# The second pair of key pages, scored behind the turn and the first half-slab

## The chip, the core and the metric

The kernel runs on one core of a Trainium2 chip. The metric is the device time of one execution in microseconds (us). The core has five engines with instruction streams of their own that meet only at semaphores: TensorE (PE in the profile; PEld is its weight load), VectorE (DVE), ScalarE (ACT), GpSimd (POOL) and SyncE (SP), which here issues nearly all DMA transfers. Each stream runs in order: an instruction that waits holds up everything behind it on its engine.

## What is computed

One decoder layer for 256 prompt tokens and 8 samples of 8 new tokens, all in float32: a half-step SwiGLU FFN; a combined projection w_in to queries, keys, values and a convolution input; 8 heads of differential attention with a linear distance bias; a causal depthwise convolution with 31 taps, gated, normalized per group; one output projection; a second FFN; a gated per-layer embedding; a final norm. For the samples, attention runs over 2048 cached keys in 16 pages that a page table names, and over the new keys:

```python
s_past = jnp.einsum('bqhmd,bkhmd->bhmqk', q, k_past)
s_new = jnp.einsum('bqhmd,bkhmd->bhmqk', q, k_new)
sc = jnp.concatenate([s_past, s_new], axis=-1) * scale
w = diff_weights(sc + alibi_bias(qpos, kpos)[None, :, None], lam)   # softmax of map 0 - lam * softmax of map 1
out = einsum(w[..., :p], v_past) + einsum(w[..., p:], v_new)
```

## The kernel before

All activations are held as [128 features, tokens], 320 tokens wide. Weights come in slabs of 128 x 2048 values (1 MB). Each float32 product is made of three matmuls of rounded parts: ACT rounds a slab to its high part (`w_hi`, in halves `wh_hi`), DVE subtracts for the low part (`w_lo`, `wh_lo`), and PE multiplies high by high, high by low and low by high.

The middle stage does the rest of w_in, the sample attention and the convolution together. The loop that the change touches runs over `it` = 2 to 7 and over four quarters `q`, 24 quarters in all. In quarter (`it`, `q`) PE does four kinds of work:

- `score(it, q)` (L1789): scores of sample `it` against 4 of its 16 key pages. They come as two pairs; a pair is one ring slot and eight matmuls, and increments `k_used`, which frees its slot.
- `turn` (L1811) and `weigh` (L1833) for the sample before, `b = it - 1`: transposing a quarter of its exponentials, then multiplying them with its value pages, also in two pairs.
- one slab of w_in in two halves (`conv_half`, 24 matmuls each), in two quarters of three: `position(it, q)` gives the convolution channel `c` and `r`, 0, 1 or 2. With `r` 0 and 1 there is a slab, with `r` 2 none.
- small matmuls for a prompt head (`head_scores`, `head_turn`, `head_values`, `head_sum`) and for the norm of a convolution channel (`conv_mean`, `conv_var`). `combine` finishes a sample at q = 0, `score_new` scores the new keys at q = 3.

Key pages, value pages and slabs of this stage share a ring of five slots, in the order of the list `ORDER` (made by `ring_order`, L101); SP walks the list and waits in `slot_free` until the instruction that used the slot's last content has run. In a quarter the order is key pair, key pair, a slab (in two quarters of three), value pair, value pair. For example, a value pair that follows a slab in its slot waits for DVE's `wl_done` (`half_low`).

DVE's order in a quarter is written out by hand (the loop behind `for it in range(2, NB)` on the vector engine). `read_scores` (L1252; its instructions have L1257) adds the bias, takes the maxima and moves the scores from PSUM to `S`. It waits twice:

```python
dve.wait_ge(k_used, KV_SLOTS * b + 2 * q + 2)
if b:
    dve.wait_ge(turned, 10 * (b - 1) + TURN_AT[q] + 2)
```

that is, for both key pairs and for the turn of the sample before, whose exponentials it overwrites. Behind it in an `r` 0 quarter with `q` above 0 come the two `half_low` (L1244), taps of the convolution (L1344), `head_read` (L1379 to L1383), at q = 3 the sums and maxima of a sample (L1286 to L1279), then `read_value` (L1311), which empties the PSUM bank that the next slab is multiplied into: `conv_half` waits for it by `d_read`. In an `r` 1 quarter taps, the same sums at q = 3, and `read_gate` (L1315) come behind it. The gate's sigmoid then stands on ACT ahead of `out_read` (L807), which makes the `O_n` that `combine` (L1867) multiplies. `score` of the next quarter waits for `s_read`, which `read_scores` increments.

Of the kernel before, what the change touches and what calls it, by code (L numbers as in the profile page):

```python
# [92 lines left out]
def slabs_at(it, q):  # L93

    if it < 2:
        return (8 * it + 2 * q, 8 * it + 2 * q + 1)
    c, r = divmod(4 * (it - 2) + q, PERIOD)
    return (16 + 2 * c + r,) if c < 8 and r < 2 else ()
# [28 lines left out]
def hymba_step(nc, x_t, slabs_ffn1, slabs_in, slabs_out, slabs_ffn2, slabs_ple, k_pool, v_pool, pages,  # L127
               state_ext, p_t, vecs, dw, lams, y_t, k_t, v_tok, conv_p, conv_s):
    ctx = ExitStack()
    with ctx:  # L130
# [267 lines left out]
        def position(it, q):  # L398
            return divmod(4 * (it - 2) + q, PERIOD)
# [1267 lines left out]
        def _(pe):  # L1667
# [77 lines left out]
            def arrived(what):  # L1745
                slot, full = ring_full(what)
                for e in range(2):
                    pe.wait_ge(ring_in[slot][e], full)
                return pages_of(slot)
# [21 lines left out]
            def conv_half(n):  # L1771
                if n % 2 == 0:
                    c = (n // 2 - 2 * HEADS) // 2
                    pe.wait_ge(d_read, n // 2)
                    if c >= 2:
                        pe.wait_ge(ln_log, c - 1)
                half_of(n, D_BANK[:, 0:NTOK])
# [8 lines left out]
                    e = nc.tensor.transpose(H_BANK[:, P * a:P * a + P], tmp[j % 2][:, t0:t0 + P], ident[:, :])  # L1786
                e.then_inc(v_turned, 1)

            def score(b, q):  # L1789

                if q == 0:
                    pe.wait_ge(qb_ready, 2 * b + 2)
                if b or q:
                    pe.wait_ge(s_read, 10 * b + 2 * q)
                for e2 in range(2):
                    keys = arrived(("K", KV_SLOTS * b + 2 * q + e2))
                    for half in range(2):
                        for j in range(4):
                            e = mm(K_BANK[half][32 * j:32 * j + 32, 256 * e2:256 * e2 + 256],
                                   Qb[b % 2][:, 4 * half + j, :], keys[:, :, 4 * half + j, :], start=True, stop=True)  # L1800
                    e.then_inc(k_used, 1)

            def score_new(b):
                pe.wait_ge(s_read, 10 * b + 8)
                for half in range(2):
                    for j in range(4):
                        e = mm(K_BANK[half][32 * j:32 * j + 32, 0:N_KEYS], Qb[b % 2][:, 4 * half + j, :],
                               kT[:, 4 * half + j, SEQ:NTOK], start=True, stop=True)
                e.then_inc(new_scored, 1)

            def turn(b, g):  # L1811

                for half in range(2):
                    n = 10 * b + TURN_AT[g] + half
                    pe.wait_ge(exped, n + 1)
                    if g == 0 and half and b:
                        pe.wait_ge(o_done, b)
                    if n >= 2:
                        pe.wait_ge(et_done, n - 1)
                    if g == "new":  # L1820
                        e = nc.tensor.transpose(T_BANK[half][:, 0:P], S[:, half, KCOLS - P:KCOLS], ident[:, :])
                    else:
                        for i in range(4):
                            at = 512 * g + P * i
                            e = nc.tensor.transpose(T_BANK[half][:, P * i:P * i + P], S[:, half, at:at + P],
                                                    ident[:, :])
                    e.then_inc(turned, 1)
# [22 lines left out]
            def weigh_new(b):  # L1850
                pe.wait_ge(et_done, 10 * b + TURN_AT["new"] + 2)
                pe.wait_ge(vtok_done, HEADS)
                for half in range(2):
                    for j in range(4):
                        head = 4 * half + j
                        mm(o_part(b, half, j), ET_new[P - N_KEYS:P, half, 32 * j:32 * j + 32],
                           vtok[P - N_KEYS:P, 2, P * head:P * head + P], start=False, stop=False,
                           skip_group_check=True)

            def combine(b):  # L1860

                pe.wait_ge(o_read, 2 * b + 2)
                pe.wait_ge(et_done, 10 * b + 10)
                if b == 0:
                    pe.wait_ge(cchain, 19)
                for half in range(2):
                    e = mm(T_BANK[1][:, 32 * half:32 * half + 32], O_n[:, half, :],  # L1867
                           comb[:, :, :].rearrange("p j q -> p (j q)"), start=True, stop=True)
                e.then_inc(comb_mm, 1)

            def head_scores(hd):
                if hd == 0:
                    pe.wait_ge(vtok_done, HEADS)
                else:
                    pe.wait_ge(sub_log, hd)
                    pe.wait_ge(h_o, hd)
                for m, out in enumerate((G_BANK, H_BANK)):
                    rows = slice(QD * m, QD * m + QD)
                    for cols, keys_n, qs in ((0, P, 0), (P, 2 * P, P)):
                        e = mm(out[:, cols:cols + keys_n], qT[rows, hd, qs:qs + P], kT[rows, hd, 0:keys_n],  # L1880
                               start=True, stop=True)
                e.then_inc(h_scored, 1)

            def head_turn(hd):
                pe.wait_ge(h_w, hd + 1)
                for i in range(3):
                    e = nc.tensor.transpose(G_BANK[:, P * i:P * i + P], S_p[:, 0, P * i:P * i + P], ident[:, :])
                e.then_inc(h_turned, 1)

            def head_values(hd):  # L1890
                pe.wait_ge(h_wT, hd + 1)
                v = [vtok[:, t, P * hd:P * hd + P] for t in range(2)]
                mm(H_BANK[:, 0:P], v[0], wT_p[:, 0:P], start=True, stop=True)
                mm(H_BANK[:, P:2 * P], v[0], wT_p[:, P:2 * P], start=True, stop=False)
                mm(H_BANK[:, P:2 * P], v[1], wT_p[:, 2 * P:3 * P], start=False, stop=True).then_inc(h_pv, 1)
# [5 lines left out]
            def conv_mean(c):  # L1901
                pe.wait_ge(tapped, TAP_STEPS * c + TAP_STEPS)
                if c == 7:
                    pe.wait_ge(s_rest, TAPS - POOL_TAPS + 1)
                else:
                    pe.wait_ge(s_tapped, TAPS * c + TAPS)
                pe.wait_ge(d_read, min(2 * HEADS + 2 * (c + 2), N_WIN))
                if c:
                    pe.wait_ge(ln_log, c)
                mm(D_BANK[:, 0:NTOK], ones[:, :], y_c[:, :], start=True, stop=True).then_inc(mean_mm, 1)  # L1910
# [38 lines left out]
            for it in range(2, NB):  # L1949
                b = it - 1  # L1950
                for q in range(GROUPS):
                    c, r = position(it, q)
                    halves = [2 * k + e for k in slabs_at(it, q) for e in range(2)]
                    halves = halves or [None, None]
                    score(it, q)
                    if r == 2 and 0 <= c - 1 < 8:
                        conv_mean(c - 1)
                    if q:
                        turn(b, q)
                    if halves[0] is not None:  # L1960
                        conv_half(halves[0])
                    if q == 0:
                        if b:
                            combine(b - 1)
                        turn(b, q)
                    if r == 0 and c < 8:
                        head_scores(c)
                    if r == 2 and c < 8:
                        head_values(c)
                    if halves[1] is not None:  # L1970
                        conv_half(halves[1])
                    if q == GROUPS - 1 and r < 2:
                        score_new(it)
                    if r == 1 and c < 8:
                        head_turn(c)
                    weigh(b, q)
                    if q == GROUPS - 1 and r == 2:
                        score_new(it)
                    if q == 1:
                        turn(b, "new")  # L1980
                    if q == 2:
                        weigh_new(b)
                    if r == 2 and 0 <= c - 1 < 8:
                        conv_var(c - 1)
                    if r == 2 and c < 8:
                        head_sum(c)
            b = NB - 1
# [164 lines left out]
```

## Time and profile before

| | before |
|---|---|
| median of 3 runs | 2710.55 us (2706.17 to 2710.88) |
| the profiled execution | 2701.93 us, span 2700.1 us |
| PE busy | 2613.1 us, 97% of the span |
| DVE busy | 1494.6 us, 55% |
| ACT busy | 948.9 us, 35% |
| POOL busy | 354.4 us, 13% |
| DMA over the span | 506.42 MB, 188 GB/s on average, up to 384 GB/s in a slice of 67.5 us |
| granted TensorE clock, mean | 0.989 of full speed |

Busy time is the union of the instructions of an engine. Matmuls of PE overlap, so the mean duration of one is longer than its step to the next. The profile is that of one execution; its own time differs from the median of the runs, and durations are to be read against the former.

### The profile page before, as it was taken

What the parts mean: (1) busy time and instruction counts of PE and PEld (TensorE: products, weight loads), DVE (VectorE), ACT (ScalarE), POOL (GpSimd) and SP (SyncE); (2) the same over time, 40 slices, a digit from 0 to 9 for tenths busy, and PEclk for the clock granted to TensorE, in tenths of its full rate; (3) what the DMA queues carried; (4) which work ended last, traced back from release to release, by engine and by line L of the source; (5) the groups of instructions that cost most, each with busy time, mean ns of one, the idle gap of its engine ahead of it and who ended that gap; (6) DMA issues with size and microseconds to landing.
All of it is one profiled execution on the core that took longest, in us unless ns stands there. A gap on an engine that the chain in (4) does not pass through costs nothing. (4 is left out here: it accounts for less than half of the span.)

```text
span 2700.1 us, 49981 instructions
## 1 busy us (share of the span) xinstructions
PE 2613.1 (97%) x20082; PEld 2544.9 (94%) x20082; DVE 1494.6 (55%) x2092; ACT 948.9 (35%) x1097; POOL 354.4 (13%) x614
## 2 busy tenths in 40 slices
PE   7999999999999999998888899999999999999997
PEld 7999999999999999977777799999999999999997
DVE  5555555555555554357787545555555555555654
ACT  5222222222222342445556443222222222222443
POOL 2000000000000120036786110000000000000323
PEclk9999999999999999999999999999999999999999
DMA  5444444344444457899999644444444444444342
GB/s 232 156 141 155 149 146 153 142 155 146 149 151 144 144 186 260 325 367 372 377 384 356 246 154 153 144 156 141 154 149 146 153 142 155 146 150 150 138 149 85
DMA packets 93411, 506.42 MB, mean 188 GB/s; under 512 B 10545, under 2 KB 10546, under 8 KB 53618
## 3 DMA queue, kind: packets, MB, share of 16 engines
q1 hardware_dynamic: 92162, 496.59, 50.6%
q0 software_dynamic: 1136, 8.32, 0.9%
q8 instruction: 71, 1.16, 0.2%
q14 instruction: 42, 0.34, 0.0%
HBM read 495.63 MB, written 9.23 MB: 187 GB/s over the span
## 5 line engine op out<-in xcount | busy, mean ns | idle before, releaser
L1672 PE MATMUL bank<-x_hi,w_hi 128*128 128x320 f32 x3456 | 1073.4, 311 | 26.0 <-DVE w_lo L1092 11.0
L1673 PE MATMUL bank<-x_lo,w_hi 128*128 128x320 f32 x3456 | 1070.4, 310 | 0.0
L1674 PE MATMUL bank<-x_hi,w_lo 128*128 128x320 f32 x3456 | 1070.3, 310 | 0.0
L1083 DVE TENSOR_TENSOR w_lo<-raw,w_hi 128x2048 fp32r<-128x2048 f32 x301 | 689.2, 2290 | 300.4 <-ACT w_hi L659 281.2
L659 ACT CAST w_hi<-raw 128x2048 fp32r<-128x2048 f32 x286 | 544.4, 1904 | 799.2 <-PE bank L1674 797.3
L1672 PEld LDWEIGHTS bank<-x_hi,w_hi 128*128 128x128 f32 x3456 | 651.0, 188 | 28.9 <-issue 14.8
L1673 PEld LDWEIGHTS bank<-x_lo,w_hi 128*128 128x128 f32 x3456 | 651.2, 188 | 0.5 <-issue 0.2
L1674 PEld LDWEIGHTS bank<-x_hi,w_lo 128*128 128x128 f32 x3456 | 651.0, 188 | 0.0
L1672 PE MATMUL bank<-mid_hi,w_hi 128*128 128x320 f32 x1408 | 435.3, 309 | 1.0 <-DVE w_lo L1083 1.0
L1674 PE MATMUL bank<-mid_hi,w_lo 128*128 128x320 f32 x1408 | 435.1, 309 | 0.0
L1673 PE MATMUL bank<-mid_lo,w_hi 128*128 128x320 f32 x1408 | 435.1, 309 | 0.0
L1156 DVE SCALAR_TENSOR_TENSOR h<-bank,h 128x320 f32<-128x320 f32 x352 | 148.0, 482 | 223.2 <-PE bank L1674 223.2
L1672 PEld LDWEIGHTS bank<-mid_hi,w_hi 128*128 128x128 f32 x1408 | 264.3, 188 | 1.5 <-issue 1.5
L1673 PEld LDWEIGHTS bank<-mid_lo,w_hi 128*128 128x128 f32 x1408 | 264.3, 188 | 0.0
L1674 PEld LDWEIGHTS bank<-mid_hi,w_lo 128*128 128x128 f32 x1408 | 264.3, 188 | 0.0
L530 POOL COPY ssq<-tmp 128x320 f32<-128x320 f32 x5 | 7.5, 1505 | 1839.8 <-ACT tmp L667 1839.8
L694 ACT ACTIVATE sig<-gated 128x320 f32<-128x320 f32 x88 | 41.6, 472 | 486.3 <-DVE gated L1123 486.3
L1123 DVE TENSOR_TENSOR gated<-bank,rinv 128x320 f32<-128x320 f32 x88 | 43.3, 492 | 217.2 <-PE bank L1674 217.2
L1757 PE MATMUL bank<-x_hi,wh_hi 128*128 128x320 f32 x512 | 162.0, 316 | 0.0
L1759 PE MATMUL bank<-x_hi,wh_lo 128*128 128x320 f32 x512 | 158.4, 309 | 0.0
L1758 PE MATMUL bank<-x_lo,wh_hi 128*128 128x320 f32 x512 | 158.2, 309 | 0.0
L613 POOL TENSOR_SCALAR tap_s<-u_s,wdw 128x64 f32<-128x64 f32 x232 | 134.5, 580 | 0.0
(220 smaller groups left out, 2039.1 us busy)
## 6 DMA issues: line engine op xcount, KB each, us to landing
raw<-slabs_ffn SPq DMA_DIRECT2D x264, 1024.0 KB, 4.7
raw<-k_pool SPq DMA_DIRECT2D x128, 512.0 KB, 6.4
raw<-v_pool SPq DMA_DIRECT2D x128, 512.0 KB, 6.1
raw<-slabs_in SPq DMA_DIRECT2D x64, 512.0 KB, 7.7
raw<-slabs_ple SPq DMA_DIRECT2D x18, 1024.0 KB, 4.8
raw<-slabs_out SPq DMA_DIRECT2D x16, 1024.0 KB, 6.4
raw<-slabs_in SPq DMA_DIRECT2D x8, 1024.0 KB, 4.8
h<-x_t SPq DMA_DIRECT2D x4, 640.0 KB, 8.3
```

The costliest lines, as they stand in the source:

```text
L613: nc.gpsimd.tensor_scalar(tap_s[k % 2][:, :, :], u_s[:, c, :, k:k + TS], wdw[:, c, k:k + 1], None, ALU.mult).then_inc(s_mult, 1)
L659: nc.scalar.copy(w_hi[n % 2][:, :, :], raw[n % 4][:, :].rearrange("p (k n) -> p k n", n=P)).then_inc(w_hi_done, 1)
L694: nc.scalar.activation(sig[f % 2][:, :], gated[:, :], ACT.Sigmoid).then_inc(sig_done, 1)
L1083: vt.tensor_tensor(w_lo[n % 2][:, :, :], raw[n % 4][:, :].rearrange("p (k n) -> p k n", n=P), w_hi[n % 2][:, :, :].bitcast(F32), ALU.subtr ...
L1123: vt.tensor_tensor(gated[:, :], bank[j][:, 0:NTOK], rinv[:, :], ALU.mult).then_inc(gated_done, 1)
L1156: e = vt.scalar_tensor_tensor(out=h[:, n, :], in0=bank[n % 8][:, 0:NTOK], scalar=0.5, in1=h[:, n, :], op0=ALU.mult, op1=ALU.add)
L1672: mm(out, w_hi[w2][:, t, :], xh, start=start, stop=False)
L1673: mm(out, w_hi[w2][:, t, :], xl, start=False, stop=False)
L1674: return mm(out, w_lo[w2][:, t, :], xh, start=False, stop=stop)
L1757: mm(out, hi[:, i, :], x_hi[:, x, :], start=x == 0, stop=False)
L1758: mm(out, hi[:, i, :], x_lo[:, x, :], start=False, stop=False)
L1759: m = mm(out, lo[:, i, :], x_hi[:, x, :], start=False, stop=x == KD - 1)
```

## The change

Only PE's order changes. `score` gets an argument for which of the two pairs it does, and the loop calls it twice. The waits for the queries and for the read scores of the quarter before stay with the first pair. At q above 0 the second pair stands behind `conv_mean`, `turn` and the first half-slab, at q = 0 behind the first half-slab, `combine` and `turn`. The first two samples' `score(0, q)` and `score(1, q)` keep both pairs together.

```diff
-            def score(b, q):
+            def score(b, q, pairs=(0, 1)):
-                if q == 0:
+                if q == 0 and 0 in pairs:
                     pe.wait_ge(qb_ready, 2 * b + 2)
-                if b or q:
+                if (b or q) and 0 in pairs:
                     pe.wait_ge(s_read, 10 * b + 2 * q)
-                for e2 in range(2):
+                for e2 in pairs:
                     keys = arrived(("K", KV_SLOTS * b + 2 * q + e2))
...
-                    score(it, q)
+                    score(it, q, (0,))
                     if r == 2 and 0 <= c - 1 < 8:
                         conv_mean(c - 1)
                     if q:
                         turn(b, q)
                     if halves[0] is not None:
                         conv_half(halves[0])
                     if q == 0:
                         if b:
                             combine(b - 1)
                         turn(b, q)
+                    score(it, q, (1,))
                     if r == 0 and c < 8:
                         head_scores(c)
...
```

## Rows read from the trace of the kernel before

**Rows 1.** Windows, quarters 6, 8: length, busy by engine, clock, DMA share, GB/s

```profile
1238.18:1251.90 13.72, 13.67 (x178) 11.39 (x177) 11.95 (x25) 7.94 (x21) 12.63 (x28) 1.00 1.02 409
...
1264.44:1278.54 14.10, 10.23 (x129) 7.47 (x121) 10.01 (x25) 10.84 (x26) 6.23 (x14) 0.76 0.95 348
```

**Rows 2.** Waits of PE from 1160 to 1471: total us, times, longest

```profile
PE bank L1845 <- DMA raw<-v_pool: 11.7, 7, 2.8
PE bank L1799 <- DMA raw<-k_pool: 6.4, 6, 1.4
...
PE bank L1867 <- ACT O_n L807: 3.9, 2, 1.9
```

**Rows 3.** Timeline of PE, quarters 6 and 7: start, us, line, [idle before]

```profile
1241.17 0.39 PE L1757 MATMUL bank<-x_hi,wh_hi 128*128 128x320 f32 x1
...
1244.87 0.93 PE L1880 MATMUL bank<-kT,qT 64*128 64x128 f32 x8
...
1251.90 1.93 PE L1799 MATMUL bank<-raw,Qb 128*32 128x256 f32 x32
...
1254.61 0.39 PE L1757 MATMUL bank<-x_hi,wh_hi 128*128 128x320 f32 x1
```

**Rows 4.** Timeline of PE, second key pairs of quarters 1 and 18

```profile
1175.63 1.07 PE L1799 MATMUL bank<-raw,Qb 128*32 128x256 f32 x16 [1.29 <-DMA raw<-k_pool]
...
1396.56 1.07 PE L1799 MATMUL bank<-raw,Qb 128*32 128x256 f32 x16 [1.44 <-DMA raw<-k_pool]
```

**Rows 5.** Timeline of DVE, quarter 6: read_scores and read_value

```profile
1241.57 0.69 DVE L1257 CUSTOM_DVE_ANT_0 S<-bank,bias_tab 128x512 f32<-128x512 f32 x1 [0.60 <-PE bank L1825]
...
1249.55 0.49 DVE L1311 TENSOR_TENSOR tmp<-bank,rinv 128x320 f32<-128x320 f32 x1 [0.24 <-PE bank L1759]
```

**Rows 6.** Timeline of DVE, quarter 3: read_scores, read_new, read_value

```profile
1202.95 0.69 DVE L1257 CUSTOM_DVE_ANT_0 S<-bank,bias_tab 128x512 f32<-128x512 f32 x1 [2.36 <-PE bank L1825]
...
1211.32 0.22 DVE L1266 CUSTOM_DVE_ANT_0 S<-bank,new_tab 128x64 f32<-128x64 f32 x1 [0.33 <-PE bank L1807]
...
1212.22 0.48 DVE L1311 TENSOR_TENSOR tmp<-bank,rinv 128x320 f32<-128x320 f32 x1
```

**Rows 7.** PE, first matmul of the first half-slab, quarters 3, 4, 15, 16

```profile
1202.56 0.39 PE L1757 MATMUL bank<-x_hi,wh_hi 128*128 128x320 f32 x1
...
1214.66 0.42 PE L1757 MATMUL bank<-x_hi,wh_hi 128*128 128x320 f32 x1
...
1359.76 0.39 PE L1757 MATMUL bank<-x_hi,wh_hi 128*128 128x320 f32 x1
...
1371.87 0.42 PE L1757 MATMUL bank<-x_hi,wh_hi 128*128 128x320 f32 x1
```

**Rows 8.** Timeline of DVE, quarter 7: read_scores, read_new, read_gate

```profile
1255.00 0.69 DVE L1257 CUSTOM_DVE_ANT_0 S<-bank,bias_tab 128x512 f32<-128x512 f32 x1 [0.36 <-PE bank L1825]
...
1262.33 0.23 DVE L1266 CUSTOM_DVE_ANT_0 S<-bank,new_tab 128x64 f32<-128x64 f32 x1 [2.75 <-PE bank L1807]
...
1264.02 0.48 DVE L1315 TENSOR_TENSOR gated<-bank,rinv 128x320 f32<-128x320 f32 x1
```

**Rows 9.** Timeline of PE, waits in quarters 8, 14 and 20

```profile
1269.01 1.06 PE L1867 MATMUL bank<-comb,O_n 128*128 128x32 f32 x4 [1.93 <-ACT O_n L807]
...
1348.83 0.78 PE L1910 MATMUL bank<-y_c,ones 128*128 128x320 f32 x2 [2.98 <-issue]
...
1430.19 1.08 PE L1825 MATMUL bank<-ident,S 128*128 128x128 f32 x4 [2.81 <-ACT S L779]
```

**Rows 10.** Windows of one or two us, columns as in rows 1

```profile
1348.00:1350.00 2.00, 1.17 (x8) 0.99 (x9) 0.91 (x2) 0.24 (x1) 0.73 (x1) 1.00 0.96 356
1432.00:1434.00 2.00, 2.00 (x34) 1.66 (x37) 2.00 (x8) 0.92 (x3) 1.83 (x6) 0.50 1.03 420
1264.00:1265.00 1.00, 1.00 (x36) 0.83 (x32) 1.00 (x4) 0.99 (x2) 0.00 (x0) 1.00 0.06 20
```

**Rows 11.** Timeline of SP: issue of value pages in quarter 6

```profile
1247.51 4.07 SPq L436 DMA_DIRECT2D raw<-v_pool  x4
```

## The prediction, made before the run

> **What bounds the kernel now.** I read the page first: TensorE (PE) is busy 97% of the span, and its share falls only in the slices from about 1150 to 1500 us, where DMA stands at 9 tenths. The change touches 24 quarters of that stretch, numbered 0 to 23 here (loop `it` 2 to 7, `q` 0 to 3). I call a quarter by its `r`: in r0 and r1 two half-slabs of w_in are multiplied, in r2 none. The windows by quarter come next [rows 1]: in quarter 6 (r0) PE is busy 13.67 of 13.72 us, in quarter 8 (r2) 10.23 of 14.10. So PE bounds r0 (and r1, whose instructions follow each other without a gap in the same way), and something else ends r2. The waits of PE over the stage name it [rows 2]: pages of values (11.7 us in 7 waits), pages of keys (6.4 us in 6), and ACT's O_n for `combine` (3.9 us in 2). The DMA moves 409 GB/s in the r0 quarter and 348 in r2 [rows 1]: it isn't full everywhere. The five ring slots are the reason. The last value pages of an r1 quarter hold the slots that the next value pages need, so the queue runs dry around each change from r1 to r2: 20 GB/s in the microsecond after 1264 [rows 10].
>
> **The change part by part.** Nothing is added or removed; eight matmuls of the second key pair move back in each of the 24 quarters.
>
> *The move on PE.* Two pairs take 1.93 us, one 0.97; a half-slab takes 3.70 from its start to the next instruction's [rows 3]. So in the 16 quarters of r0 and r1 the second pair comes later by a half-slab and a turn, and what stood behind it comes 0.97 earlier; in r2 only a turn and small matmuls are passed. Between the matmuls of these rows no gap over 0.1 us shows, so the move itself is 0, with 0.1 us either way in 16 quarters as bounds: -1.6 to +1.6.
>
> *The waits for keys that go.* Four of the six waits stand before the second pair: 1.29 us in quarter 1, 1.44 in quarter 18 [rows 4], one of the same form and length in quarter 15 and a short one in quarter 12. The half-slab alone (3.70) covers each. Waits for the first pair stay. The value pages of the next quarter are issued when PE has used the present ones, so what quarters 1 and 18 gain is kept: -1.29 and -1.44; up to 0.8 of the first can be lost to transfers still under way. Quarter 15 is counted below. That of quarter 12 is worth nothing, since quarter 14 waits for something that doesn't depend on it (below).
>
> *VectorE (DVE) waits longer.* DVE reads the scores in `read_scores`, which waits for both pairs and for the turn of the same quarter. Today the turn ends last: in quarter 6 reading began at 1241.57, after 0.60 us of waiting for the turn [rows 5]. After the change the half-slab starts at 1241.17 - 0.97 = 1240.20 and the pair is done 3.70 + 0.97 later, at 1244.87; reading begins near 1245.0, 3.45 us later. That is so in the 12 quarters of r0 and r1 with q above 0. DVE is in order, and behind the reading stand both `half_low` of the next slab, taps of the convolution, `head_read` and `read_value`. In r2 and at q = 0 the pair ends when the turn ended: no delay.
>
> *Who waits for DVE, from r0 to r1.* The first half-slab of r1 writes the bank that `read_value` empties. In quarter 6, from 1241.57 to 1250.04, less 0.24 of waiting, DVE needs 8.2 us for this [rows 5]: the bank is free at 1253.2, and PE wants it at 1254.61 - 0.97 = 1253.64 [rows 3]. Cost 0, by 0.4 us, and the same in quarters 9, 18 and 21. In quarter 3 (q = 3) the sums and maxima of the whole sample stand in between: 1202.95 to 1212.70, less 0.33 of waiting, 9.4 us [rows 6]. After: half-slab at 1202.56 - 0.97 = 1201.59, pair done at 1206.26, reading from 1206.4, bank free at 1215.8. PE wants it at 1214.66 - 0.97 = 1213.7 [rows 7] and starts at 1215.9: 1.2 us later than today, and the pair that used to stand before this half-slab is still to come, 0.97. Cost +2.2. Quarter 15 is the other with q = 3: half-slab at 1359.76 - 0.97 - 1.44 = 1357.35, reading from 1362.2, bank free at 1371.6 against 1371.87 - 0.97 - 1.44 = 1369.5 wanted [rows 7]. It starts 0.2 us earlier than today, with 0.97 to come: +0.7, the 1.44 saved included.
>
> *From r1 to r2 at q = 3 (quarters 7 and 19).* Reading began at 1255.00 and will begin at 1258.45. From there to the end of `read_gate` (1264.50) were 9.5 us, 2.75 of them waiting for `score_new` [rows 8]; this wait is the cover, and 6.75 us of work end at 1265.2, 0.7 later. The gate's sigmoid on ACT precedes O_n, for which `combine` of quarter 8 waited 1.93 us until 1269.01 [rows 9]; it comes some 0.6 later. And the second pair, done so far before that wait, now follows it: +0.97. Together +1.6, and once more in quarter 20, which has the other O_n wait of rows 2: +3.2. In quarter 14 `conv_mean` waited 2.98 us [rows 9] for taps that don't depend on the pair; the pair now follows: +1.0. In the other r2 quarters the value pages come last and the order before them is free: 0.
>
> *SyncE's queue.* The slot of the second pair is released 4.5 us later, and in quarter 6 the issue of the next value pages, at 1247.51 [rows 11], waits for `half_low` on DVE, so it comes 3.45 us later, near 1251. From that issue to the dry spell at 1264 the queue moves five slots, 5 x 1.05 MB, 12.8 us at 409 GB/s: it reaches these pages only near 1251 today. The delay so opens a gap of 1 to 2 us there and closes the one at 1264, where PE's use of the slots sets the issue; the pages for which PE waits in r2 come as before. I take 0; the bounds are 1 us either way in the six periods with such a quarter, -6 to +6.
>
> Sum: -1.29 - 1.44 + 2.2 + 0.7 + 3.2 + 1.0 = +4.4 us. The profiled execution took 2701.93 us (span 2700.1 and 1.8 around it), 8.6 below the median of the runs shown. What I worked out is a difference, so it goes onto the median: 2710.55 + 4.4 = 2715.0.
>
> **The rivals.**
>
> *DVE becomes the bound (slower, 2724).* DVE is busy 11.95 of 13.72 us in quarter 6 [rows 1]; with 3.45 us of new waiting that is more than the quarter. For it: 0.4 us of room is little where taps of one shape differ by more than that over a quarter. Against: the chain is made of the same instructions in each of these quarters, and r2, with DVE busy 10.01 of 14.10, gives room to catch up. It decides as soon as the chain takes over 8.6 us; then the r0 quarters 6, 9, 18 and 21 pay as quarter 3 does, up to 2.2 each: 4.4 + 8.8 = +13.2.
>
> *The clock falls in the new stalls (slower, 2721).* After the wait of 2.81 us that ended at 1430.19 PE stood at 0.50 granted clock, 1.2 GHz, and still did in 1432 to 1434 [rows 9, 10]. Some 6 us at half speed lose 3. If the stalls before the half-slab of quarters 4 and 16 do this, 2 x 3 come on top: +10.4. Against: in the stretch with the 2.98 us of quarter 14 the clock stayed at 1.00 [rows 10]. The Trainium skill (TensorE: Matmul & The Clock Gate, Part 1: The HAM clock gate) has the array's clock halved when it has been idle and released by activity. The trace agrees after the first of these two waits and not after the second; by that rule the time would be this rival's.
>
> *The dry spells shrink (faster, 2704.6).* Pages that queue behind a running transfer need no start, and PE waits 11.7 us for values [rows 2]. If the later burst lets the queue meet the next issue without a stop, half of that may go, -6; and if DVE catches up in quarters 3 and 15, the 2.2 goes and the 0.7 becomes -1.4: 4.4 - 6 - 2.2 - 2.1 = -5.9. Against: PE's use of the slots sets the issue, and DVE's 9.4 us are work.
>
> **How the numbers follow.** Forecast 0.52, DVE bound 0.21, clock 0.12, dry spells 0.15. About 0.2%, 5.4 us, is what a measurement of this kernel can tell from no change; the three runs spread over 4.7. The forecast of +4.4 lies inside; its own spread of some 4 us puts 0.33 within, 0.17 above and 0.02 below. DVE and clock give 0.31 above and 0.02 within, the dry spells 0.09 faster and 0.06 within. So faster 0.11, same 0.41, slower 0.48. The range goes from 2704 (most of the dry spells' case) to 2727 (DVE with the queue's bound partly on top); the forecast alone would span 2710 to 2720.
>
> **What would show it.** No wait for keys before the second pair. `read_scores` waiting for PE's score line and no more for the turn, and 3.4 us later in 12 quarters. A PE stall near 2 us before the first half-slab of quarters 4 and 16, and none in 7, 10, 19 and 22. Value pages of r1 quarters issued some 3 us later, a smaller dip of DMA at the change from r1 to r2 and a new one near the start of r1. I am wrong if stalls stand before the half-slabs of the four quarters that I left free, if the waits for values change by over 4 us in total, or if matmuls behind the moved pair show gaps of their own.

## The result and the profile after

The changed kernel takes 2710.41 us in the median of 20 runs, the kernel before 2705.34 us in 20 runs beside it. The ratio is 1.0016, with a 95% interval from 1.0009 to 1.0023: 4.3 us slower (2.4 to 6.2). Runs far outside the rest are left out of the ratios: one of 5177 us here, and beside the experiments one of 3211 and one of 10133 us. The two profiled executions lie 7.8 us apart, 2700.1 and 2707.9 us of span. The one before took 3.4 us less than the median of its kernel, so this pair of profiles shows more than the change is worth.

The waits of PE from 1160 to 1480, where the loop of the changed kernel stands (columns as in [rows 2]):

```profile
PE bank L1845 <- DMA raw<-v_pool: 9.7, 7, 2.4
PE bank L1825 <- ACT S L779: 5.4, 3, 2.8
PE bank L1825 <- ACT ET_new L787: 4.9, 3, 2.0
PE bank L1867 <- ACT O_n L807: 3.8, 2, 2.0
...
PE bank L1799 <- DMA raw<-k_pool: 2.1, 2, 1.8
PE bank L1910 <- DVE y_c L1348: 1.8, 2, 1.0
PE bank L1799 <- issue: 1.8, 1, 1.8
PE bank L1799 <- DVE g_max L1266: 1.6, 1, 1.6
```

Against [rows 2] the key waits went from 6.4 to 2.1 us and the value waits from 11.7 to 9.7. Four lines are new: turns that wait for ET_new (4.9 us), two waits of the score line of 1.8 and 1.6 us, and `conv_mean` (L1910) waiting for DVE's taps in quarters 8 and 20 (0.8 and 1.0 us). The profile names DVE for the second wait of the score line and no releaser (`issue`) for the first; the DVE rows of quarter 3 below show what that one ended with. PE's timeline shows where the stalls stand:

```profile
1210.28 1.07 PE L1799 MATMUL bank<-raw,Qb 128*32 128x256 f32 x16 [1.75 <-issue]
...
1295.89 1.06 PE L1825 MATMUL bank<-ident,S 128*128 128x128 f32 x8 [2.05 <-ACT ET_new L787]
1296.71 0.39 PE L1757 MATMUL bank<-x_hi,wh_hi 128*128 128x320 f32 x1
...
1301.92 1.07 PE L1799 MATMUL bank<-raw,Qb 128*32 128x256 f32 x16
...
1375.34 1.07 PE L1799 MATMUL bank<-raw,Qb 128*32 128x256 f32 x16 [1.57 <-DVE g_max L1266]
...
1459.57 0.63 PE L1825 MATMUL bank<-ident,S 128*128 128x128 f32 x4 [2.04 <-ACT ET_new L787]
```

The waits at 1210.28 and 1375.34 stand before the first pairs of quarters 4 and 16, those at 1295.89 and 1459.57 before the turns of quarters 10 and 22. The half-slab after the turn at 1295.89 ran from 1296.71 to 1301.92, 5.2 us instead of 3.7.

The same quarters as in [rows 1], with the same columns:

```profile
1236.53:1250.20 13.67, 13.61 (x177) 11.29 (x176) 9.33 (x19) 6.38 (x14) 12.67 (x26) 1.00 0.95 371
1263.07:1279.39 16.32, 10.80 (x128) 6.87 (x120) 10.47 (x25) 10.83 (x26) 8.29 (x19) 0.79 0.87 337
```

Quarter 6 has its length of before (13.67 against 13.72 us) with DVE busy 2.6 us less in it (9.33 against 11.95), as it waits longer and finishes part of the work in quarter 7; quarter 8 is 2.2 us longer. DVE in quarter 3, answering to [rows 6], and in quarter 6, to [rows 5]:

```profile
1201.91 0.69 DVE L1257 CUSTOM_DVE_ANT_0 S<-bank,bias_tab 128x512 f32<-128x512 f32 x1 [5.05 <-PE bank L1799]
...
1209.80 0.23 DVE L1266 CUSTOM_DVE_ANT_0 S<-bank,new_tab 128x64 f32<-128x64 f32 x1
...
1209.95 0.22 DVE L1266 CUSTOM_DVE_ANT_0 S<-bank,new_tab 128x64 f32<-128x64 f32 x1
...
1210.70 0.48 DVE L1311 TENSOR_TENSOR tmp<-bank,rinv 128x320 f32<-128x320 f32 x1
...
1243.31 0.69 DVE L1257 CUSTOM_DVE_ANT_0 S<-bank,bias_tab 128x512 f32<-128x512 f32 x1 [3.58 <-PE bank L1799]
...
1250.71 0.48 DVE L1311 TENSOR_TENSOR tmp<-bank,rinv 128x320 f32<-128x320 f32 x1
```

Reading now waits for the score line, L1799, and no more for the turn. In quarter 6 it begins 6.8 us after the quarter's start (1236.53) instead of 3.4.

Lengths of quarters, each from the start of its first pair to that of the next, before and after in the two profiled executions:

```
quarters       before            after             difference   forecast
1              13.98             12.81             -1.2         -1.3
18             15.08             13.57             -1.5         -1.4
3 + 4          13.77 + 12.53     15.05 + 12.89     +1.6         +2.2
15 + 16        14.63 + 12.52     14.87 + 12.88     +0.6         +0.7
8, 20          14.10, 15.60      16.32, 16.63      +3.2         +3.2
14             11.48             11.96             +0.5         +1.0
10, 22         12.73, 12.71      16.65, 15.12      +6.3          0
2              11.77             10.57             -1.2          0
the other 12                                       +1.7          0
sum                                                +10.1        +4.4
```

### The profile page after: what moved, and what is told of

Same layout as the page of the kernel before. It is cut to its first block and busy times, and to the rows that moved or that the text cites. A ratio compares the mean times of both kernels' runs of the same rounds, so it can differ in the third digit from the quotient of the medians.

```text
span 2707.9 us, 49981 instructions
## 1 busy us (share of the span) xinstructions
PE 2619.3 (97%) x20082; PEld 2543.6 (94%) x20082; DVE 1491.0 (55%) x2092; ACT 948.5 (35%) x1097; POOL 351.3 (13%) x614
## 5 line engine op out<-in xcount | busy, mean ns | idle before, releaser
L1129 DVE TENSOR_TENSOR tmp<-bank,rinv 128x320 f32<-128x320 f32 x88 | 43.3, 492 | 162.8 <-PE bank L1674 162.5
```

The lines of the kernel that those rows point to most:

```text
L1129: vt.tensor_tensor(tmp[f % 2][:, :], bank[j][:, 0:NTOK], rinv[:, :], ALU.mult).then_inc(evacuated, 1)
```

## The experiments

Every kernel was timed beside the kernel before, in five rounds but for one, and each ratio is against that kernel, with its 95% interval. In us it is taken times 2705. Waits of experiments are those from 1160 to 1485 us.

**Reading late, and nothing else.** The kernel before, with one wait on DVE:

```diff
                 dve.wait_ge(k_used, KV_SLOTS * b + 2 * q + 2)
+                if b >= 2 and q and slabs_at(b, q):
+                    dve.wait_ge(half_mm, 2 * slabs_at(b, q)[0] + 1)
```

> The kernel before, with one wait added: in r0 and r1 quarters with q above 0 read_scores on DVE also waits for the end of the first half-slab. PE's order and the release of ring slots stay as before. Theory (DVE's late reading is what the change costs): the stalls of the changed kernel appear here too, before the first pair of quarters 4 and 16 (1.5 to 2 us each) and before the turn of quarters 10 and 22 behind ET_new (2 us each), without the gain at key waits: +5 to +9 us against before. Rival (the later release of key slots and the queue cost it): 0, within 2 us. Rival (PE's own order costs it): 0, within 2 us.

Measured: 1.0021 (1.0013 to 1.0030), +5.7 us. PE's waits there, with `weigh` at L1847, the score line at L1801 and the turn at L1827:

```profile
PE bank L1847 <- DMA raw<-v_pool: 15.0, 9, 3.3
PE bank L1801 <- DMA raw<-k_pool: 7.6, 7, 1.9
...
PE bank L1801 <- issue: 3.3, 2, 1.6
...
PE bank L1827 <- ACT ET_new L787: 2.7, 2, 1.4
```

PE's order and the release of the key slots are those of the kernel before, and the same four stalls stand there: 1.6 us each before the first pairs of quarters 4 and 16 (`issue`), 1.3 and 1.4 before the turns of quarters 10 and 22, where I expected 2. In quarter 4 the pair starts at 1217.51, and the last instruction of `read_new` on DVE begins at 1217.32. So DVE's late reading is enough for these stalls; neither late key slots nor PE's new order is needed.

The queue isn't as before in this kernel, though. `half_low` stands behind the reading, and it frees slots for value pages. SP's waits for it, in the kernel before, in this one and in the changed kernel, one row of each:

```profile
SPq L436 <- DVE wh_lo L1244: 23.1, 7, 4.0
```
```profile
SPq L436 <- DVE wh_lo L1244: 41.2, 7, 8.2
```
```profile
SPq L436 <- DVE wh_lo L1244: 18.8, 6, 3.4
```

Here PE waits 15.0 us for values instead of 11.7 [rows 2], and part of the 5.7 us may be that; this run doesn't separate it. In the changed kernel the waits for values fell, to 9.7.

**DVE's wait filled.** The changed kernel, with work from behind `read_scores` put ahead of it at q above 0:

```diff
                     if r == 0:
...
-                        if it < NB:
+                        if it < NB and not q:
                             read_scores(it, q)
                         if q and c < 8:
                             half_low(2 * (17 + 2 * c))
                         if 0 <= c - 1 < 8:
                             taps(c - 1, 11, 15)
+                        if it < NB and q:
+                            read_scores(it, q)
...
                     if r == 1:
...
-                        if it < NB:
+                        if it < NB and not q:
                             read_scores(it, q)
                         if 0 <= c - 1 < 8:
                             taps(c - 1, 20, 26)
+                        if it < NB and q:
+                            read_scores(it, q)
```

> The changed kernel, with DVE's order alone edited: at q above 0 the first half_low and the taps 11 to 15 (r0), or the taps 20 to 26 (r1), go ahead of read_scores and fill its wait. Theory (DVE's late reading): about 3 of the 3.4 us are given back, head_max and read_value come as in the kernel before, the stalls of quarters 4, 16, 10 and 22 go; 6 to 8 us less than the changed kernel, 1 to 4 below before. Rival (slots and queue): as the changed kernel, +4 us against before, within 2. Rival (PE's order): the same, +4.

Measured: 0.9991 (0.9983 to 1.0000), -2.4 us, 6.7 us below the changed kernel's +4.3. The waits of the score line behind DVE are gone, and of ET_new's 4.9 us 1.1 are left:

```profile
PE bank L1803 <- DMA raw<-k_pool: 2.4, 3, 1.1
...
PE bank L1829 <- ACT ET_new L787: 1.1, 2, 0.8
```

PE's order is the change's, and the key slots are released as late as in it: SP waits 39.8 us for the score line here and 39.7 in the changed kernel. So late key slots aren't what makes the change slow, and PE's order by itself doesn't take it above the kernel before. That order isn't free, though (see *The move itself* below). The value pages, unlike the keys, come earlier again: SP waits 7.2 us for `half_low`.

**r2 quarters as before.**

```diff
-                    score(it, q, (0,))
+                    score(it, q, (0,) if r < 2 else (0, 1))
...
-                    score(it, q, (1,))
+                    if r < 2:
+                        score(it, q, (1,))
```

> The changed kernel, but in r2 quarters both pairs stand together at the start as before. Theory: quarters 8, 14 and 20, where the second pair stands behind waits for O_n or the taps, each give back 1 to 1.5 us, the rest stays: some 3 us less than the changed kernel, about +1 us against before. Rival (PE's order costs it everywhere alike): a third of the cost goes, 1.5 us. Rival (DVE alone): no change against the changed kernel, +4.

Measured: 1.0011 (1.0002 to 1.0020), +3.0 us. That is 1.3 below the changed kernel, in the direction expected and less than the 3 us; the intervals overlap, so by itself it doesn't separate the theory from its rivals. The stalls behind DVE and ET_new are all there:

```profile
PE bank L1825 <- ACT ET_new L787: 4.3, 2, 2.3
PE bank L1799 <- DVE g_max L1266: 3.2, 2, 1.6
```

**Both edits.**

> Both of the last two edits: DVE's wait filled, and r2 quarters as before. Theory: only the key waits' gain is left, 4.5 us below before, within 2. Rival (slots and queue): +1 to +4 against before. Rival (DVE becomes the bound whatever its order): above before.

Measured: 0.9987 (0.9978 to 0.9995), -3.5 us. Only 1.0 us of waits for keys and 0.3 us behind ET_new are left, while the waits for values are 13.5 us against 11.7 [rows 2]: part of what the key waits gave may have gone there.

```profile
PE bank L1849 <- DMA raw<-v_pool: 13.5, 8, 2.9
...
PE bank L1803 <- DMA raw<-k_pool: 1.0, 2, 0.7
```

**The pair directly behind the turn.** At q above 0 ahead of the first half-slab:

```diff
                     if q:
                         turn(b, q)
+                        score(it, q, (1,))
                     if halves[0] is not None:
                         conv_half(halves[0])
                     if q == 0:
...
                         turn(b, q)
-                    score(it, q, (1,))
+                        score(it, q, (1,))
```

> The changed kernel, but at q above 0 the second pair stands directly behind the turn, ahead of the first half-slab (q = 0 as in the change). Theory: reading begins no later than before, so the stalls of quarters 4, 16, 10 and 22 are absent; the key waits of quarters 1, 15 and 18 keep 0.4 to 0.6 us each, since a turn of 0.84 us is all that covers them; quarters 8, 14 and 20 pay as in the change. Between -1 and +2 us against before. Rival (the later release of slots costs it): between before and the changed kernel as well, but with the stalls. Rival (the half-slab ahead of the pair is what the gain needs): +4 as the changed kernel.

Measured: 0.9997 (0.9988 to 1.0006), no difference. No wait behind DVE's maxima is left and 0.8 us behind ET_new, but the waits for keys are 5.1 us in 9: a turn covers too little. Quarters 8, 14 and 20 take 43.4 us together in its profile and 41.2 in that of before, which is more than the 1.3 us of key waits saved.

**ET_new first on ACT.** The changed kernel, with the copy of ET_new ahead of the head's exponentials in quarters 9 and 21:

```diff
-                    if q == 2:
+                    if q == 2 and r != 1:
                         copy_ET(b, "new")
...
+                    if r == 0 and q == 1:
+                        copy_ET(b, "new")
                     if r == 0 and c < 8:
                         head_exps(c)
```

> The changed kernel, with ACT's order alone edited: in quarters 9 and 21 the copy of ET_new goes ahead of the head's exponentials, which wait for DVE. Theory (the turn of quarters 10 and 22 waits for ET_new behind DVE's late head_max): these two waits of 2.05 us go, and the half-speed half-slab behind one of them: 3 to 5 us less than the changed kernel, within 1.5 us of before. Rival (the turn there waits for something else of ACT that comes as late): no change, +4 against before.

Measured: 1.0008 (0.9999 to 1.0017), +2.2 us: 2.1 less than the changed kernel, where I expected 3 to 5. The two intervals overlap, so the 2.1 isn't clear of noise; the waits are. Both ET_new waits of 2 us are gone, so that was what the turn waited for. But the first key pairs of the same two quarters, which had come without a wait, now wait:

```profile
1295.90 1.07 PE L1801 MATMUL bank<-raw,Qb 128*32 128x256 f32 x16 [1.03 <-DMA raw<-k_pool]
...
1454.18 1.07 PE L1801 MATMUL bank<-raw,Qb 128*32 128x256 f32 x16 [1.09 <-DMA raw<-k_pool]
```

Part of the gain so became waits for keys of 1.0 and 1.1 us. Why these keys are late I didn't test. The traces point at the second pair of quarter 8: it stands behind a stall of 2.8 us and starts at 1274.63, its slot comes free that late, and from 1276 to 1278 the DMA moves 51 GB/s. Five profiles have the r2 pair moved, and in four of them the first pair of quarter 10 waits 0.8 to 1.1 us for keys; in the three with r2 as before it doesn't wait.

**DVE's order alone.** The filled order of DVE with PE's order of before.

> The kernel before, with the DVE order of the filled kernel and PE's order as before: the pairs stand together. Theory: the gain of the filled kernel comes from the key waits that the move hides, so DVE's order alone gives nothing: within 1.5 us of before, with the key waits of 6.4 us still there; reading is some 3 us later here without a reason, so up to +3 with stalls in quarters 4 and 16. Rival (DVE's order is the whole gain): -2 to -4 us.

Measured: 0.9996 (0.9987 to 1.0005), with 10.1 us of key waits in its profile. Its interval overlaps that of the combined kernel, so both were measured again side by side:

> The best kernel so far once more (the pair moved in r0 and r1 quarters only, DVE's wait filled), beside the next one on the same chip. Theory (the gain is the hidden key waits): -3 to -5 us against before, and 2 us or more below the next kernel. Rival (DVE's order is the gain): both the same within 1 us.

> DVE's order alone, PE's order as before. Theory: within 1.5 us of before, 2 us or more above the kernel beside it. Rival (DVE's order is the gain): -3 to -5 us, as the other.

Measured: 0.9984 (0.9973 to 0.9994) for the combined kernel, 0.9999 (0.9989 to 1.0009) for DVE's order alone; medians 2700.92 and 2704.62, and 2705.43 for the kernel before. The means of their 12 runs each differ by 4.2 us, 2.5 either way (95%). So the gain of 4.3 us (1.6 to 7.3) needs the moved pair and isn't that of DVE's order.

**The changed kernel once more**, one execution of 2712.66 us, without rounds:

> The changed kernel once more, for a second profile. Theory: the stalls of quarters 4, 16, 10 and 22 stand in it again, each within 0.5 us; the waits for value pages differ by up to 3 us from one execution to the next.

```profile
PE bank L1825 <- ACT ET_new L787: 4.3, 4, 2.0
...
PE bank L1799 <- DVE g_max L1266: 1.8, 1, 1.8
...
PE bank L1799 <- issue: 1.7, 1, 1.7
```

The stalls of quarters 4 and 16 (1.71 and 1.81 us) and of 22 (2.05) stand again; quarter 10 has 1.20 behind ET_new after 0.78 for keys, so the expectation of half a us failed there. A wait of PE for ACT in quarter 12 was 1.95 us here and 0.63 in the first profile. The waits for values were 11.3 us against 9.7.

## Why the prediction was right, step by step

- *Time and sign.* Forecast +4.4 us; measured +4.3 by the ratio (2.4 to 6.2) and +5.1 by the medians of 20 runs. That they meet to 0.1 us is luck. In the pair of profiles the loop grew by 10.1 us, 2.3 more than the spans, which also hold what differed outside it. The terms that I had summed came to +3.3 there instead of +4.4, and those that I had at 0 to +6.8: quarters 10 and 22, quarter 2, and the other twelve. Two steps failed, the quarters 10 and 22 and the cost of the move itself, both below.
- *The waits for keys that go.* Right. Quarters 1 and 18 gained 1.2 and 1.5 us against 1.29 and 1.44, and no second pair waits for keys. All 2.1 us left are first pairs.
- *DVE reads later.* Right: in quarter 6, 3.4 us later against the quarter's start (forecast 3.45), behind 3.58 us of waiting for the pair. The kernel with this delay alone was 5.7 us slower than before, and filling the delay brought the changed kernel from +4.3 to -2.4.
- *Quarters 4 and 16.* The price was about right, the instruction wrong. I had the half-slab wait for `read_value`. In fact the first pair waited, 1.75 and 1.57 us, and the half-slab not at all: at q = 0 the first pair waits for the maxima of the whole sample before, and `read_new`, which ends them, comes just ahead of `read_value` in the same late chain. In quarter 3 its second instruction began at 1209.95, and the pair started at 1210.28. I forecast +2.2 and +0.7; measured +1.6 and +0.6.
- *Quarters 8 and 20.* +2.2 and +1.0 for 1.6 each. The sum is as forecast, its parts only roughly. I had the pair cost 0.97 behind the wait for O_n. It now stands behind a second wait too, that of the turn, in a stretch where the granted clock was 0.50, and took 1.94 us there in both quarters instead of 1.07. The clock was 0.50 in a part of these quarters before, too (0.76 over quarter 8 [rows 1], 0.79 now), so what the clock adds isn't separated.

```profile
1267.64 0.63 PE L1867 MATMUL bank<-comb,O_n 128*128 128x32 f32 x4 [1.96 <-ACT O_n L807]
...
1271.55 1.08 PE L1825 MATMUL bank<-ident,S 128*128 128x128 f32 x4 [2.81 <-ACT S L779]
1272.56 1.94 PE L1799 MATMUL bank<-raw,Qb 128*32 128x256 f32 x16
```

- *Quarters 7, 10, 19 and 22 free.* Wrong for 10 and 22, the first step that failed, and the stalls there are nearly the sign that I had named for being wrong: they stand before the turn, one place ahead of the half-slab. I asked who waits for DVE's `read_value` and found 0.4 us of room, and that room was there: the half-slab of quarter 7 started without a wait. I didn't follow `head_max`, directly ahead of it, to ACT. The head's exponentials wait for it, and in quarters 9 and 21 (q = 1) the next thing behind them on ACT is the copy of ET_new, for which the turn of the next quarter waits. DVE, ACT:

```profile
1292.88 0.68 DVE L1383 TENSOR_REDUCE head_max<-S_p 128x2 f32<-128x512 f32 x1
```
```profile
1293.60 0.40 ACT L813 ACTIVATE S_p<-S_p,head_max 128x128 f32<-128x128 f32 x1 [5.81 <-DVE head_max L1383]
...
1295.48 0.42 ACT L787 COPY ET_new<-bank 64x128 f32<-64x128 f32 x2
```

  The copy ends at 1295.9 and the turn starts at 1295.89. It is the wait that the kernel with ET_new first removed. The two quarters cost 6.3 us in the profile; that experiment gave back 2.1 of the ratio's 4.3, not clear of noise and less the new waits for keys. The cost of quarters 10 and 22 in the ratio therefore stays open.
- *SyncE's queue.* Right that the gap moves, and too small. The value pages of quarter 6 are issued 12.5 us after the quarter's start instead of 9.3, and the dip at the change from r1 to r2 is gone (410 GB/s at 1264). Instead the DMA falls around the start of quarter 7, to 107 GB/s from 1249 to 1250, and below 250 GB/s in four of the five microseconds from 1248, where I had 1 to 2 us. I overlooked quarters 8 and 20: there the second pair stands behind the turn's stall, its slot is freed late, and the DMA moves 51 GB/s from 1274 to 1276 and 12 GB/s from 1437 to 1439. In the changed kernel no cost of all this shows: the waits for pages fell, 11.7 to 9.7 us for values and 6.4 to 2.1 for keys. The issue, and two windows:

```profile
1248.99 4.36 SPq L436 DMA_DIRECT2D raw<-v_pool  x4
```
```profile
1249.00:1250.00 1.00, 1.00 (x43) 0.80 (x32) 0.97 (x3) 0.00 (x0) 0.92 (x3) 1.00 0.45 107
...
1264.00:1265.00 1.00, 0.24 (x5) 0.12 (x2) 0.96 (x3) 0.98 (x2) 0.00 (x0) 1.00 1.00 410
```

- *The move itself.* The second step that failed: forecast 0, at most 1.6, by a tenth of a us in each quarter. Quarters without any wait show more. Quarter 7 (r1) went from 12.54 to 12.87 us, quarters 9 and 21 (r0) from 13.24 and 13.23 to 13.38. Quarter 7 has 12.86 or 12.87 in the filled and the combined kernel too, and 12.55 and 12.54 in the two where PE's order is that of before (the late reading, DVE's order alone). So it is PE's order that costs 0.33 us in r1 and 0.14 in r0. If all eight quarters of either kind pay that, it is 3.8 us, an estimate. Quarter 7, changed kernel, then two starts from the kernel before, to be read with those of [rows 3]:

```profile
1250.20 1.07 PE L1799 MATMUL bank<-raw,Qb 128*32 128x256 f32 x16
1251.20 1.09 PE L1825 MATMUL bank<-ident,S 128*128 128x128 f32 x8
1252.05 0.39 PE L1757 MATMUL bank<-x_hi,wh_hi 128*128 128x320 f32 x1
...
1255.75 1.07 PE L1799 MATMUL bank<-raw,Qb 128*32 128x256 f32 x16
1256.75 0.42 PE L1757 MATMUL bank<-x_hi,wh_hi 128*128 128x320 f32 x1
...
1260.46 0.43 PE L1807 MATMUL bank<-kT,Qb 128*32 128x64 f32 x16
```
```profile
1253.76 1.09 PE L1825 MATMUL bank<-ident,S 128*128 128x128 f32 x8
...
1261.83 0.43 PE L1807 MATMUL bank<-kT,Qb 128*32 128x64 f32 x16
```

  From start to the next start, two split pairs take 2.00 us and two joined ones 1.86; two half-slabs with a pair between them take 7.41, directly behind each other 7.22. The gain of the filled and the combined kernel is what is left after this.
- *The rivals.* DVE did not become the bound of every r0 quarter: quarter 6 kept its length. The clock stayed at 1.00 after the stall of quarter 4 and fell to 0.50 after that of quarter 10, where the half-slab took 1.5 us more. By the rule of the Trainium skill (TensorE: Matmul & The Clock Gate, Part 1: The HAM clock gate), idling should halve it; the trace agrees after the 2.05 us of quarter 10 and not after the 1.75 us of quarter 4. The windows:

```profile
1298.00:1300.00 2.00, 2.00 (x9) 2.00 (x9) 1.10 (x3) 1.04 (x4) 1.80 (x5) 0.50 1.00 336
...
1212.00:1214.00 2.00, 2.00 (x15) 2.00 (x15) 1.89 (x8) 2.00 (x8) 1.83 (x5) 1.00 0.91 303
```

  The dry spells did shrink at the change to r2 and opened elsewhere, without a gain in the sum.

## What to carry to other kernels

Moving work later on the engine that bounds hides a wait there and makes a longer one on each engine that reads its result. Follow every instruction queued behind that reader, each to the engine that waits for it, and not only the last one or the one next to the bound. Then put independent work ahead of the reader: the same move that lost 4.3 us won 3.5 and 4.3 us, in two measurements, once DVE's order had been adapted and the quarters without cover had been left out. And price the split itself in a quarter without waits: here it took 0.33 us in quarter 7, though no gap showed between its matmuls.

## What was not expected of the hardware

Stalls of one length had different effects on the clock: 1.75 us in quarter 4 and 2.04 us in quarter 22 left it at 1.00, 2.05 us in quarter 10 was followed by 0.50. Nor did length order them: the 2.98 us of quarter 14 left it at 1.00 in the kernel before, and 2.20 us in the same place of the changed kernel were followed by 0.50 from 1352 to 1354. A DMA that stood below 250 GB/s for four of five microseconds around the start of quarter 7 delayed nobody there: no instruction of PE waited for pages between 1250 and 1263.
